# Gate writes in lots of sixteen, first gate pieces loaded and multiplied at earlier rows

**Trace summary.** The page is one execution under the profiler, slowest core; times in us unless marked ns, Lnnn a source line. Parts: engine busy times, 40 slices in busy tenths (PEclk is TensorE's granted clock), DMA queues, the critical chain, the costliest instruction groups (busy, mean ns, idle before and its releaser), DMA issues.

```text
span 4077.8 us, 30207 instructions
## 1 busy us (share of the span) xinstructions
PE 3282.5 (80%) x11390; PEld 2132.7 (52%) x11390; DVE 2448.8 (60%) x3694; ACT 364.8 (9%) x818; POOL 1363.6 (33%) x1003
## 2 busy tenths in 40 slices
PE   3898888999887995999700059999999999999970
PEld 3743333576646883577600024587448854687430
DVE  6429999547614486971153265555656655656579
ACT  0202222022310002010000000000000000000000
POOL 0006666200000131058878852222222222222243
PEclk9899898985598997999855579999999999999995
DMA  9532222367348786446644499999999999999995
GB/s 286 176 124 73 71 83 83 104 216 259 116 165 277 250 312 213 170 131 170 175 107 89 93 378 417 419 421 419 417 419 421 421 417 416 412 422 419 419 409 236
DMA packets 374481, 1083.24 MB, mean 266 GB/s; under 512 B 62481, under 2 KB 263745, under 8 KB 272065
## 3 DMA queue, kind: packets, MB, share of 16 engines
q0 software_dynamic: 119872, 574.80, 37.5%
q1 hardware_dynamic: 254464, 506.51, 34.4%
HBM read 1055.89 MB, written 25.35 MB: 265 GB/s over the span
## 4 chain that ended last, share of the span: by engine, by line
DMA 33%; POOL 13%; DVE 12%; PE 8%; issue 4%; ACT 0%; DVEq 0%; POOLq 0%; PEldq 0%
DMA region_b<-in_expert_v,picks 18%; DMA region_b<-in_expert_u,picks 14%; POOL gmat L1413 11%; PE ps L1237 6%; DVE area L1605 3%; DVE region_b L1588 3%; POOL region_b L1406 2%; PE ps L1264 2%; DMA wring<-in_expert_v,picks 1%; DVE small L1474 1%; DMA wring<-in_w_qp 1%; POOL wring L1406 0%; ACT area L1318 0%; DVE resid L1492 0%; DVE resid L1493 0%
## 5 line engine op out<-in xcount | busy, mean ns | idle before, releaser
L1290 PE MATMUL ps<-area,wring 128*128 128x256 f32 x4096 | 888.4, 380 | 13.4 <-ACT wring L1367 9.2
L1588 DVE CUSTOM_DVE_ANT_0 region_b<-region_b,area 128x2048 f32<-128x2048 f32 x230 | 525.4, 2292 | 621.9 <-DMA region_b<-in_expert_u,picks 619.9
L1290 PEld LDWEIGHTS ps<-area,wring 128*128 128x128 f32 x4096 | 780.0, 191 | 122.9 <-issue 9.6
L1301 PE MATMUL ps<-wring 128*128 128x512 f32 x1024 | 445.2, 598 | 391.6 <-issue 382.8
L1406 POOL DMA_INDIRECT region_b<-in_expert_u,picks x230 | 288.9, 1256 | 1120.0 <-DVE hidden L1588 738.5
L1605 DVE SCALAR_TENSOR_TENSOR area<-region_b,small,area 128x2048 f32<-128x2048 f32 x196 | 460.8, 2351 | 281.0 <-DMA region_b<-in_expert_v,picks 278.1
L1301 PEld LDWEIGHTS ps<-wring 128*128 128x128 f32 x1024 | 196.1, 192 | 639.0 <-issue 637.3
L1413 POOL DMA_INDIRECT gmat<-small,picks x256 | 428.9, 1675 | 104.9 <-issue 77.4
L1301 PE MATMUL ps<-wring,area 128*128 128x512 f32 x1024 | 440.1, 592 | 0.0
L1406 POOL DMA_INDIRECT region_b<-in_expert_v,picks x200 | 235.7, 1178 | 548.3 <-DVE area L1605 514.2
L1301 PEld LDWEIGHTS ps<-wring,area 128*128 128x128 f32 x1024 | 194.6, 190 | 244.9 <-issue 244.9
(11 more groups left out here) (279 smaller groups left out, 3146.5 us busy)
## 6 DMA issues: line engine op xcount, KB each, us to landing
wring<-in_expert_ut SPq DMA_DIRECT2D x128, 1024.0 KB, 9.0
wring<-in_expert_v SPq DMA_DIRECT2D x128, 1024.0 KB, 9.1
wring<-in_w_ada SPq DMA_DIRECT2D x48, 2048.0 KB, 9.5
wring<-in_w_in SPq DMA_DIRECT2D x16, 2048.0 KB, 9.2
wring<-in_w_out SPq DMA_DIRECT2D x16, 2048.0 KB, 9.2
wring<-in_w_qp SPq DMA_DIRECT2D x16, 2048.0 KB, 10.1
gmat<-zero POOLq DMA_DIRECT2D x16, 1024.0 KB, 16.3
resid<-in_x SPq DMA_DIRECT2D x8, 1024.0 KB, 12.5
```

Source lines behind the costliest of these rows:

```text
L1290: mm = pe.matmul(ps[:, 6 + n % 2, 0:DT], w[:, k, :], h2T_rest[:, k, P:3 * P], start=(k == 0), stop=(k == KD - 1))
L1301: mm = pe.matmul(ps[:, n, :], piece[a // LEN][:, a % LEN, P * (n // 4):P * (n // 4 + 1)], stream[i % NSTREAM][:, 512 * (n % 4):512 * (n % ...
L1588: dve.tensor_tensor_reduce(gather_buf[b], gather_buf[b], h2[t], 1.0, 0.0, ALU.mult, ALU.add, hiddens[t][:, s:s + 1]).then_inc(row_used, 1)
```

**Timings so far.**

| | before |
|---|---|
| time, median of 3 | 4083.65 us (4078.97 to 4084.86) |
| time of the profiled execution | 4079.93 us |
| its span in the profile | 4077.8 us |
| busy: PE / DVE / POOL / ACT | 80% / 60% / 33% / 9% |
| mean DMA throughput | 266 GB/s |
| gate writes (L1413) | 256, POOL busy 428.9 us, mean 1675 ns |
| row gathers expert_u (L1406) | 230 in region_b, POOL busy 288.9 us |
| row gathers expert_v (L1406) | 200 in region_b, POOL busy 235.7 us |
| weighted row (L1605) | 2351 ns each |

**Reference program.**

```python
def _peer(h, w_qp, sub_keys, expert_u, expert_v):      # h (1, 512, 2048)
    q = (t @ w_qp).reshape(T, 8, 2, 128)
    s = jnp.einsum('thic,ikc->thik', q, sub_keys)
    top_s, top_i = lax.top_k(s, 16)
    cand = top_s[:, :, 0, :, None] + top_s[:, :, 1, None, :]
    best_s, best = lax.top_k(cand.reshape(T, 8, 256), 16)
    experts = i0 * 128 + i1              # 8 heads x 16 experts for each token
    gates = jax.nn.softmax(best_s, axis=-1)
    ...
    act = jax.nn.gelu(einsum('td,thkd->thk', t, expert_u[experts]))
    return einsum('thk,thkd->td', gates * act, expert_v[experts])

def reference(...):
    ...          # adaLN, attention + S5 mixer, output projection, layernorm -> x
    h2 = _layernorm(x) * (1.0 + sc2) + sh2
    ffn = _peer(h2, w_qp, sub_keys, expert_u, expert_v)
    return _layernorm(ALPHA * x + (1.0 + gt2) * ffn, ln2_g, ln2_b)
```

**Modification.** The second half of the gate writes is issued sixteen ahead of a row gather, over 8 rows from row 67, and not five over 26 rows. The first two gate pieces are loaded at row 75 and not 95, and the four pieces of the first chunk are multiplied behind rows 84, 97, 110 and 124 and not 103, 115, 127 and 139. The loads of pieces 2 to 5 move with them. The pieces of the other chunks stay where they were.

```diff
--- before.py
+++ after.py
@@ -1101,8 +1101,8 @@
             uses.append(buffer.count(b))
             held[b] = r
 
-        SCATTER_A, SCATTER_B, GATE_LOAD = 54, 67, 95
-        MULT_AT = (103, 115, 127, 139) + tuple(60 + 110 * c + z for c in (1, 2, 3) for z in (35, 49, 63, 76))
+        SCATTER_A, SCATTER_B, GATE_LOAD = 54, 67, 75
+        MULT_AT = (84, 97, 110, 124) + tuple(60 + 110 * c + z for c in (1, 2, 3) for z in (35, 49, 63, 76))
 
         def picked_by(t, h):
 
@@ -1429,8 +1429,8 @@
                         if SCATTER_A <= r < SCATTER_A + 8:
                             for t, s in lots_a[16 * (r - SCATTER_A):16 * (r - SCATTER_A + 1)]:
                                 scatter(t, s)
-                        if SCATTER_B <= r < SCATTER_B + 26:
-                            for t, s in lots_b[5 * (r - SCATTER_B):5 * (r - SCATTER_B + 1)]:
+                        if SCATTER_B <= r < SCATTER_B + 8:
+                            for t, s in lots_b[16 * (r - SCATTER_B):16 * (r - SCATTER_B + 1)]:
                                 scatter(t, s)
                         if r == GATE_LOAD:
                             pool.wait_ge(tr_ok, 4 * 3)
```

**Forecast.** The prediction took the row chain, paced by saturated DMA, to end last. 45 us for moved gathers less 36 us of earlier writes gave +9, one choice of experts +1: 4093 us, range 4074 to 4108.

**Effect.** The kernel needs nearly the same time, 0.42% more.

The changed kernel takes 4097.20 us (4093.66 to 4099.04), the kernel before beside it 4078.52 us: the ratio is 1.0042, with a 95% interval of 1.0029 to 1.0054, or some 17 us slower. The forecast was 4093 us. The profiled execution of the changed kernel has a span of 4091.5 us where the one before has 4077.8 (+13.7); it reached the second half of the writes 6.8 us earlier than the one before, ahead of anything that the change touches (traced once more, further down, the same kernel came there at 2054.52, like the one before), so that the part of it that counts is +20.5 us.

A forecast was written before the change was run, and what follows sets the result against it.

The forecast's parts named there:

- the row chain ends last: At the kernel's end: 514 rows of 1.05 MB, paced by saturated DMA, end at 4078 us; TensorE finishes at 3955.
- The writes end about 36 us earlier: Second half of the gate writes: eight lots of 32.1 us take 257 us where 293.5 are spent now.
- 18 gathers cost 45 us in the full stretch: Behind the writes: 18 gathers that ran in an idle DMA move there, 18.9 MB at 419 GB/s, 45 us.
- The exchange: Writes ending 36 us earlier against 45 us for 18 gathers in the full stretch: the end moves by +9 us.
- One choice of experts, mostly hidden by the buffers: Behind the writes: one VectorE choice, about 9 us, now falls there, mostly hidden by the buffers: +1 us.
- TensorE's lead: First expert_v product about 40 us earlier, near 2355; lead partly lost waiting for row 205, costing the row chain nothing.
- The rival: TensorE's stream holds the end, its 40 us carried through at least by half: 4063 us; faster by over 0.2%: 0.15.

**Why the prediction was right, and which term was mis-sized.**

The main cause of the measured 17 us: in lots of sixteen GpSimd is through with the writes when the chain of row gathers has come to row 75 and not to row 93, and one of VectorE's choices of experts, 9 us long, which used to run under the writes, falls behind them, where the row chain has nothing to hide it. VectorE frees no buffer meanwhile, and the DMA engines fall to 126 GB/s for 12 us. With the choices alone moved back under the writes the changed kernel took 4084.68 us, 1.0003 times the time of before; without that it took 1.0042 and on a second occasion 1.0039. The rest is an exchange that is nearly even.

That the row chain ends last, at the pace of the saturated DMA, was right. In a kernel whose later gate multiplications were moved too, TensorE ended 32 us earlier, at 3923 us, and the kernel took 1.0045 times the time before; in one with lots of three TensorE started 39 us later and it took 0.9987.

"The writes end about 36 us earlier": 39 us. Besides some 1.4 us for each gather left out, the writes became quicker, with a mean of 1623 ns and not 1675.

That 18 gathers cost 45 us in the full stretch is borne out by the traces: of the 59 us that this stretch grew by, 58 are accounted for, 45 of them by these bytes. The exchange nets +6 us by the trace and not +9; in the timed runs with the choices moved back some 1 us of loss is left, with an interval of 4 us either way. The reverse, lots of three, had 41.2 us against 41.3 in its trace and took 5 us less than before. The Trainium skill, page "DMA: Bandwidth & Descriptors", section "Where 436 GB/s comes from", names a ceiling of 435 GB/s on the SBUF side, and the 419 to 421 GB/s of the full stretches here lie under it. The same section says that between HBM and SBUF a limit of about 358 GB/s on the HBM side binds; this kernel, on one core, is measured above that, and the measurement decides.

One choice of experts, mostly hidden by the buffers, for +1 us: this is the step that failed. It measured +8.4 us in the trace, 7.3 in a second trace of the changed kernel, and with the choices moved back the stretch behind the writes took 8.3 us less. In the timed runs it is some 14 us: 16 (1.0042 against 1.0003) less the 2 that early choices bring in the kernel before, with an uncertainty of 7. Four buffers did not bridge it: for 9 us the only engine that frees them stood still for the rows, no gather was issued, and what was in flight had landed before the pause was over: VectorE then took three rows without a wait for a DMA.

That TensorE's lead would be partly lost at row 205, and that this costs the row chain nothing: it was lost wholly, 39.9 us, and it did cost nothing that could be measured. With the first loads and multiplications put back to their old rows the kernel took 1.0043 times the time before, the same as with them moved.

The rival, in which TensorE's stream holds the end and the kernel takes 4063 us, did not come about, as these runs show. The Trainium skill, page "Perfetto Trace Analysis", section "Optimization Strategies", advises in general to keep the matmul engine as busy as possible; in this kernel, where another chain ends last, a lead of 32 us at TensorE's end brought nothing.

The total, 4093 against 4097 us, is nearer than the sum deserves, and that part is luck. The forecast was +10 us on a time before of 4083.65; beside the changed kernel the one before took 4078.52, so that the same sum would have given some 4088. The change itself was +17 us: one term was too large by about 3 us and another too small by 7. Two things stay open. The early choices give back 14 us by the timed runs where the hole in the trace is 8; the uncertainty of 7 us leaves room for both numbers to be the same. And the DMA engines of the changed kernel lost 4.7 us more after 3800 us in one trace but only some 1.5 in the other, which no run isolated.

**What to carry to other kernels.**

Where a late stretch is limited by bytes, work that moves bytes can pay in an earlier stretch in which the DMA engines idle, if it costs the engine that issues it less than the bytes take at the full rate: weigh the two, both from the trace (here 2.2 to 2.4 us for each gather against 2.5 us, so nearly even). When a stage is shortened, look at what other engines did under it: what falls out behind it is exposed. An earlier start of an engine that doesn't end last can be worth nothing, as TensorE's 40 us were here.

**What the runs showed of the hardware.**

Most indirect writes of GpSimd take 1.55 to 1.58 us. In lots of five or sixteen one write behind each gather is slow, nearly always the fourth, which starts 6.9 us after that gather: 2.0 to 2.8 us each. In the second half, 26 of 128 writes took over 2 us where 25 gathers ran among them, and 8 where 7 did; the longest took 3.2 us. In lots of three, where no fourth write stands behind a gather, it is mostly the gathers that are slow, 1.7 to 2.3 us and not 1.0. Why is not shown. Over all 256 writes the mean went from 1623 to 1675 ns with 18 more gathers among them. A gather of 1 MB thus costs GpSimd 2.2 to 2.4 us in this stage, where its own instruction mostly takes 1.0 us and its gap 0.3.
